# Order changes in a two-layer hybrid decoder step: a half-size product ahead of the ninth gate and up unit, sums and splits moved around the norms, index tiles and chunks reordered

## The chip, the cores and the metric

The kernel runs on one NeuronCore of a Trainium2 chip. The metric is the device time of one execution in microseconds (us). The engines are named TensorE (PE; its weight loads PEld), VectorE (DVE), ScalarE (ACT), GpSimd (POOL) and SyncE (SP), whose queue issues most DMAs.

## The reference, cut to what matters

One inference step of a decoder trunk with two layers. A prompt of 1024 tokens and 32 sample tokens go through it together: 1056 rows, d_model 1024, all float32. Each layer does this:

```
h = rmsnorm(x, g_pre_mix);  proj = h @ w_in          # 14 parts, among them the indexer's q, k and weights
C: index scores relu(qi . ki) summed over 4 heads, top 256 keys per query, attention over these
A, B, D: short convolution, dilated attention, chunked gate
x = x + rmsnorm(m @ w_o, g_post_mix)                 # m: the four mixers' outputs side by side
h = rmsnorm(x, g_pre_ffn)
x = x + rmsnorm((silu(h @ w_gate) * (h @ w_up)) @ w_down, g_post_ffn)     # d_ff = 2816 = 22 blocks of 128
```

## The kernel before

**Layout.** The activations lie transposed in SBUF, channels on the partitions, as 8 chunks (k) of 128 channels by 1056 tokens. The channel mixer (`channel`, from L2104) works in thirds (th) of 352 tokens. Each engine has its own program, written out by hand in order; only semaphores join them, so that a wait holds up all that stands behind it on its engine.

**Projection and index (`units`, L601).** The input projection is a list of units (g, n, th): block g of the columns, tile n of 128 tokens (n = 8 is the tile of the 32 sample tokens). The first 18 units are index tiles 0 to 4 (units 0 to 4), value tiles 0 to 2 (units 5 to 7), index tiles 5 to 8 (units 8 to 11) and value tiles 3 to 8 (units 12 to 17). The sample tile's unit is short: its sum over channels has been done beside an earlier unit, and one matmul (L747) adds up the parts. Behind each of the units 8 to 17 TensorE does one chunk of the index scores (`index_heads`, L780): `chunks` (L614) lists the queries' tile n with up to 512 keys, and the chunks of the tiles 2 to 7 are 384, 512, 512, 128, 512, 256, 512, 384, 512 and 512 keys wide. Four heads are four matmuls into four banks. ScalarE takes each through a relu (L968); VectorE multiplies it with the head's weight and adds it to the scores (L1150, L1153). A chunk's matmuls wait for all four relus of the chunk before it, and its relus wait for VectorE's four operations on the chunk before, one by one.
Each index unit is rotated by VectorE (`rotate`, L1111 to L1140) and transposed by TensorE (`turn`, L770) four units later. In layer 1 VectorE first computes the new x of the last 352 tokens (`new_x_left`, L1349 to L1357, eight pairs of operations), then small constants, then rotates unit 0.

**Output projection and norms.** Every float32 operand is split into a high part that the fast matmul format holds exactly (ScalarE copies it) and a rest (VectorE or GpSimd subtracts), and three products hi*lo, hi*hi and lo*hi replace one. ScalarE, VectorE and GpSimd split w_o and m chunk by chunk at the start (L2701, L3029, L2945). Each of the 8 blocks d of the result is 24 matmuls (L2443) in a bank of its own. ScalarE's `keep` squares and copies a block (L2674, L2677), GpSimd adds the squares up (`add_y`, L2929), TensorE sums them over the partitions (`mix_sum_1`), ScalarE takes the root (`root`, L2683), VectorE the reciprocal (`invert`, L3033), scales and adds to x (L3047, L3051). Then the same again for the norm ahead of the FFN: `square_x` (L2688), `add_x` (L2936), `mix_sum_2` (L2447), `root`, `invert`, then for each k the scaled h (L3059), its high part (`split_h`, L2693) and its rest (L3063). All of this is laid out in time against the mix of the next third.

**Gate and up units.** Behind the mix come 12 units n = 0 to 11 of 24 matmuls (blocks 0 and 1 of the FFN as gate and up, `seq`, L2227): units 0 to 7 are thirds 0 and 1, units 8 to 11 are third 2. The weights come with `load` (L2281), `split_w` (L2697) and `rest_of_w` (L2940). Units 7 to 11 share banks with earlier ones (`unit_bank`). `silu` (L2741) and `multiply_up` (L3072) take them out.

**Half-size products.** The other 20 FFN blocks are done by a 7-product scheme: `product(q, pos)` (from L2533) multiplies sums of half-size weight blocks with sums of half-size activations (`comb_raw`, s5, s1, s2, s7, s6). Activation sums are made by VectorE (`sum_comb`, L3039), rounded by ScalarE (`round_comb`, L2755) and their rest taken by VectorE (L3077); weight sums likewise (`sum_weight` L3086, `round_weight` L2766, `rest_of_weight` L3130; the first seven rests are VectorE's). A product is 24 matmuls of 264 columns (L2547) and waits for its weight's rest, for a free bank and for its activation's rest. In the before all products stand behind unit 11.

Of the kernel before, what the change touches and what calls it, by code (L numbers as in the profile page):

```python
# [6 lines left out]
ALU = mybir.AluOpType  # L7
ACT = mybir.ActivationFunctionType
AX = mybir.AxisListType
F32 = mybir.dt.float32  # L10
# [29 lines left out]
KC = D // P  # L40
FC = FF // P
NS = DB * DT
TILES = SEQ // P + 1
PT = SEQ // P
# [466 lines left out]
def mix_in(c, st):  # L511
# [89 lines left out]
    units = [(g, n, 0) for g, tiles in ((IX, range(T0)), (CV, range(T1)), (IX, range(T0, TILES)), (CV, range(T1, TILES))) for n in tiles]  # L601
# [12 lines left out]
    chunks = [(n, a, min(512, (n + 1) * P - a)) for n in range(TOPK // P, PT) for a in range(0, (n + 1) * P, 512)]  # L614
    HC = PAST // 512
# [56 lines left out]
    with nc.Block() as block:  # L672
# [430 lines left out]
        def _(dve):  # L1103
# [245 lines left out]
            def new_x_left():  # L1349

                dve.reciprocal(rstd_y, rstd_y).then_inc(left_inv, 1)
                dve.wait_ge(left_inv, 1)
                for k in range(KC):
                    dve.scalar_tensor_tensor(out=c.xT[:, k, left], in0=c.xT[:, k, left], scalar=g_y[:, k:k + 1], in1=rstd_y,
                                             op0=ALU.mult, op1=ALU.mult).then_inc(left_scaled, 1)
                    dve.wait_ge(left_scaled, k + 1)
                    dve.tensor_tensor(c.xT[:, k, left], c.xT[:, k, left], hT[:, k, left], ALU.add).then_inc(left_x, 1)  # L1357
# [35 lines left out]
            for i in range(NU):  # L1393
                g, n, th = units[i]
                if i in rope_at:
                    rotate(i)
# [682 lines left out]
def channel(c, st):  # L2079
# [149 lines left out]
    unit_bank = lambda n: n if n < 7 else (0, 1, 7, 2, 3)[n - 7]  # L2229
# [47 lines left out]
    with nc.Block() as block:  # L2277
        @block.sync
        def _(sp):
            def load(j):  # L2280
                sp.dma_start(w_raw[j][:, :, :], sources[j]).then_inc(w_in[j], 16)  # L2281
# [56 lines left out]
            load(3)  # L2338
            for k in (K1, K2):
                sp.wait_ge(x_done, 2 * KC + k.stop)  # L2340
                sp.dma_start(xpark[:, k, of(2)], xT[:, k, of(2)]).then_inc(parked[2], 16)
            load_pair(0)
# [97 lines left out]
        def _(pe):  # L2440
# [58 lines left out]
            for n, (j, th) in enumerate(seq):  # L2499
                user = bank_user(n)  # L2500
                if user is None:
                    d = unit_bank(n)
                    pe.wait_ge(m_sq, 2 * KC + d + 1)
                    pe.wait_ge(mix_kept, 2 * KC + d + 1)
                    if d == 7:
                        pe.wait_ge(m_root, 6)
                else:
                    pe.wait_ge(mul if up(user) else sg_done, nth[user])
                if th == 0:
                    pe.wait_ge(w_lo_done, j + 1)  # L2510
                for k in range(KC):
                    if j == 0:
                        pe.wait_ge(h_lo, KC * th + k + 1)
                    ins = terms(unit_bank(n), w_hi[j][:, k, :], w_lo[j][:, k, :], act_hi[:, k, of(th)], act_lo[:, k, of(th)], k == 0, k == KC - 1)
                ins.then_inc(mm, 1)
                if n == 1:
                    mix_sum_1(2)
                if n == 6:
                    mix_sum_2(2)
# [30 lines left out]

            for q in range(NQ):
                for pos in range(7):
                    product(q, pos)
# [110 lines left out]
        def _(act):  # L2664
# [51 lines left out]
            keep(1, 5)  # L2716
            keep(1, 6)
            root(2)
# [15 lines left out]
            keep(2, 6)  # L2734
            split_h(1, 4, 5, 6, 7)
# [6 lines left out]

            split_w(1)
            root(5)
            split_w(2)
            silu(0)
            silu(1)
            split_w(3)
            square_x(2, *range(KC))
            root(6)  # L2750
            split_h(2, *range(KC))
# [15 lines left out]

            def keep_product(q, pos):
# [13 lines left out]
            round_comb("s5")  # L2782
# [3 lines left out]
            for m in range(3):  # L2786
                round_weight(m)
# [135 lines left out]
        def _(pool):  # L2923
# [18 lines left out]
            for k in range(KC):  # L2942
                if k:
                    pool.wait_ge(wo_hi_done, k)
                pool.tensor_tensor(wo_lo[:, k, :], wo_raw[:, k, :], wo_hi[:, k, :].bitcast(F32), ALU.subtract).then_inc(wo_lo_done, 1)  # L2945
# [16 lines left out]
            add_y(2, 4, 5, 6, 7)  # L2962
            rest_of_w(1)
            rest_of_w(2)
# [59 lines left out]
        def _(dve):  # L3024
# [15 lines left out]

            dve.wait_ge(g_in, 64)
            for th in range(3):
                invert(2 * th + 1)
# [34 lines left out]

            def sum_weight(m):
                e, src = m % NT, weight(m)  # L3080
                if len(src) == 1:
                    return
                dve.wait_ge(w2_in[m // 7 % 2], 32 * (m // 14 + 1))
                if m >= NT:
                    dve.wait_ge(p_mm, m - NT + 1)
                dve.tensor_tensor(t_raw[e][:, :, :], *src).then_inc(t_sum, 1)  # L3086
# [40 lines left out]
            def rest_of_weight(m):  # L3127
                e, src = m % NT, weight(m)
                dve.wait_ge(t_hi_done, m + 1)
                dve.tensor_tensor(t_lo[e][:, :, :], t_raw[e][:, :, :] if len(src) > 1 else src[0], t_hi[e][:, :, :].bitcast(F32),  # L3130
                                  ALU.subtract).then_inc(t_lo_done, 1)

# [3 lines left out]
            sum_weight(0)  # L3136
            sum_weight(1)
# [5 lines left out]
            rest_of_weight(0)  # L3143
# [139 lines left out]
```

## Time and profile before

| | us |
|---|---|
| runs | 3017.43, 3017.16, 3014.57 (median 3017.16) |
| the profiled execution | 3017.33 |
| its span, first to last instruction | 3015.2 |
| TensorE busy in it | 2916.3 |
| mean granted clock of TensorE | 0.992 |

The profiled execution's own time is 2.1 us over its span, and 0.2 us over the median of the runs. Lines (L...) are lines of the kernel before. PE, DVE, ACT and POOL are the engines as above; a time in square brackets behind a row is how long the engine sat idle before it and what released it.

### The profile page before, as it was taken

To read this page: it belongs to the slowest core of one execution; us is meant where nothing else is said; L and a number is where in the kernel's file an instruction comes from. 1 tells how busy PE (TensorE), PEld (TensorE's weight loads), DVE (VectorE), ACT (ScalarE), POOL (GpSimd) and SP (SyncE) were. 2 spreads that over 40 slices of the span, in tenths; PEclk is the share of its full clock that TensorE was granted. 3 is DMA by queue.
4 is the path that set the end of the run, shared out by engine and by line. 5 is a ranking of instruction groups with operands and counts; after the bars stand their busy time and mean duration, and the time that the engine had idled before them with its cause. 6 is when DMAs were issued, how large, how long until landed. Compare 5 with 4: busy or idle time off the path is not lost. (4 is left out here: it accounts for less than half of the span.)

```text
span 3015.2 us, 53292 instructions
## 1 busy us (share of the span) xinstructions
PE 2916.3 (97%) x20746; PEld 2541.2 (84%) x20746; DVE 1783.4 (59%) x3508; ACT 1371.4 (45%) x2618; POOL 1119.2 (37%) x846
## 2 busy tenths in 40 slices
PE   8999999999999999999999999998999999999998
PEld 6777756559999999999977777665699999999998
DVE  5579675546865455444555896754578554554551
ACT  4367525555543333444333765354645333334442
POOL 3003031215346656554700110313152555564442
PEclk9999999999999999999999999999999999999999
DMA  5120225553222222667621112356523222236763
GB/s 181 43 65 29 96 89 183 194 187 126 84 76 86 75 82 77 193 183 221 177 71 46 38 46 96 125 174 204 196 63 102 86 65 78 86 98 202 212 195 115
DMA packets 392242, 357.58 MB, mean 119 GB/s; under 512 B 33601, under 2 KB 354010, under 8 KB 391994
## 3 DMA queue, kind: packets, MB, share of 16 engines
q1 hardware_dynamic: 371514, 282.86, 30.9%
q0 software_dynamic: 20480, 71.32, 7.0%
q8 instruction: 167, 2.74, 0.4%
q14 instruction: 81, 0.66, 0.1%
HBM read 299.66 MB, written 54.44 MB: 117 GB/s over the span
## 5 line engine op out<-in xcount | busy, mean ns | idle before, releaser
L750 PE MATMUL ps<-w_in_slots,hT 128*128 128x256 f32 (+1 forms) x2048 | 446.8, 374 | 3.8 <-PEq L214 2.1
L750 PEld LDWEIGHTS ps<-w_in_slots,hT 128*128 128x128 f32 x2048 | 373.0, 192 | 59.1 <-issue 12.8
L2971 POOL TENSOR_TENSOR t_lo<-t_raw,t_hi 128x512 fp32r<-128x512 f32 x190 | 257.0, 1353 | 308.1 <-ACT t_hi L2766 219.0
L2443 PE MATMUL ps<-a_lo,wd_hi 128*128 128x352 f32 x1056 | 345.8, 327 | 5.8 <-DVE a_lo L3120 5.3
L2443 PE MATMUL ps<-a_hi,wd_hi 128*128 128x352 f32 x1056 | 340.5, 322 | 0.0
L2443 PE MATMUL ps<-a_hi,wd_lo 128*128 128x352 f32 x1056 | 340.1, 322 | 0.0
L2994 POOL TENSOR_TENSOR wd_lo<-wd_raw,wd_hi 128x1024 fp32r<-128x1024 f32 x96 | 212.2, 2217 | 210.1 <-ACT wd_hi L2814 209.9
L3086 DVE TENSOR_TENSOR t_raw<-w_pair,w_pair 128x512 f32<-128x512 f32 x120 | 130.6, 1088 | 268.0 <-PE ps L2547 268.0
L2547 PE MATMUL ps<-s_lo,t_hi 128*128 128x264 f32 x960 | 273.4, 285 | 0.0
L2547 PE MATMUL ps<-s_hi,t_lo 128*128 128x264 f32 x960 | 273.2, 285 | 0.0
L2547 PE MATMUL ps<-s_hi,t_hi 128*128 128x264 f32 x960 | 272.8, 284 | 0.0
L2766 ACT ACTIVATE t_hi<-t_raw 128x512 fp32r<-128x512 f32 x200 | 126.1, 633 | 258.0 <-DVE t_raw L3086 258.0
L2547 PE MATMUL ps<-x_comb,t_hi 128*128 128x264 f32 x1280 | 235.5, 285 | 2.2 <-DVE t_lo L3130 2.2
L753 PE MATMUL ps<-hT,w_in_slots 128*128 128x352 f32 x768 | 229.7, 460 | 0.0
L1205 DVE TENSOR_SCALAR_CACHE_REDUCE mask_c<-score,sel_cand 128x1024 bf16<-128x1024 f32 x248 | 219.1, 939 | 0.4
L2814 ACT ACTIVATE wd_hi<-wd_raw 128x1024 fp32r<-128x1024 f32 x144 | 140.5, 982 | 172.1 <-DMA wd_raw<-in_w_down 162.5
L753 PEld LDWEIGHTS ps<-hT,w_in_slots 128*128 128x128 f32 x768 | 145.1, 190 | 80.9 <-issue 1.6
L2443 PEld LDWEIGHTS ps<-a_lo,wd_hi 128*128 128x128 f32 x1056 | 198.5, 188 | 9.1 <-DVE a_lo L3120 7.0
L2547 PEld LDWEIGHTS ps<-x_comb,t_hi 128*128 128x128 f32 x1280 | 197.8, 188 | 3.1 <-DVE t_lo L3130 3.1
L2443 PEld LDWEIGHTS ps<-a_hi,wd_hi 128*128 128x128 f32 x1056 | 198.6, 188 | 1.3
L2443 PEld LDWEIGHTS ps<-a_hi,wd_lo 128*128 128x128 f32 x1056 | 198.6, 188 | 0.0
L2547 PE MATMUL ps<-act_lo,t_hi 128*128 128x264 f32 x640 | 181.5, 284 | 1.0 <-ACT sg L2780 1.0
(424 smaller groups left out, 7065.2 us busy)
## 6 DMA issues: line engine op xcount, KB each, us to landing
wd_raw<-in_w_down SPq DMA_DIRECT2D x192, 192.0 KB, 3.0
wd_raw<-in_w_down SPq DMA_DIRECT2D x96, 256.0 KB, 3.4
a_in<-apark SPq DMA_DIRECT2D x132, 176.0 KB, 3.9
w_pair<-in_w_gate SPq DMA_DIRECT2D x40, 512.0 KB, 5.2
w_pair<-in_w_up SPq DMA_DIRECT2D x40, 512.0 KB, 5.1
w_in_slots<-in_w_in SPq DMA_DIRECT2D x18, 1024.0 KB, 5.4
apark<-a SPq DMA_DIRECT2D x40, 264.0 KB, 2.1
apark<-t_up SPq DMA_DIRECT2D x40, 264.0 KB, 4.0
```

The lines of the kernel that those rows point to most:

```text
L750: ins = pe.matmul(ps[:m, bank[i], 0:w], hT[:, k, cols(n)], W[:, g % 2, k, 0:w], start=(k == 0), stop=(k == KC - 1))
L753: ins = pe.matmul(ps[:, bank[i], 0:TH], W[:, g % 2, k, n * P:(n + 1) * P], hT[:, k, th * TH:(th + 1) * TH], start=(k == 0), stop=(k == KC ...
L1205: return dve.tensor_scalar(junk[x], score[x], value, None, ALU.is_ge, ALU.add, accum_out=acc)
L2443: ins = pe.matmul(bank(b), w, x, start=first and i == 0, stop=end and i == 2)
L2547: ins = pe.matmul(ps[:, b + h, 0:QT], w[:, k, :], x[:, k, h * QT:(h + 1) * QT], start=opens and k == 0 and i == 0, stop=closes and k == HK ...
L2766: act.activation(t_hi[e][:, :, :], t_raw[e][:, :, :] if len(src) > 1 else src[0], ACT.Copy).then_inc(t_hi_done, 1)
L2814: act.activation(wd_hi[u % 2][g][:, :, :], wd_raw[u % 2][:, a:b, :], ACT.Copy).then_inc(wd_hi_done, 1)
L2971: pool.tensor_tensor(t_lo[e][:, :, :], t_raw[e][:, :, :] if len(src) > 1 else src[0], t_hi[e][:, :, :].bitcast(F32), ALU.subtract).then_in ...
L2994: pool.tensor_tensor(wd_lo[u % 2][:, a:b, :], wd_raw[u % 2][:, a:b, :], wd_hi[u % 2][g][:, :, :].bitcast(F32), ALU.subtract).then_inc(wd_l ...
L3086: dve.tensor_tensor(t_raw[e][:, :, :], *src).then_inc(t_sum, 1)
```

## The change

- The sample tile's value unit moves from unit 17 to unit 14, and the chunks 2 and 3 of the index scores change places (128 keys behind unit 10, 512 behind unit 11).
- In layer 1 `rotate(0)` moves from behind `new_x_left` to between its fifth and sixth pair.
- GpSimd's first rest of w_o waits for VectorE's first rest of m.
- `mix_sum_2(0)` moves ahead of the last chunk of block 6 in the second third, and `root(2)` ahead of `keep(1, 6)`.
- `split_w(1)` moves into the middle of `split_h(1, ...)`, and `rest_of_w(1)` ahead of `add_y(2, 7)`.
- `load_pair(0)`, the first pair of FFN weights for the products, moves ahead of the last third's parking.
- `sum_comb("s5")` moves ahead of the last third's first norm (`invert(5)`) and its rounding ahead of `square_x(2, ...)`; in its old place stand `sum_weight(0)` and `sum_weight(1)`. `round_weight(0)` moves to behind `root(6)`, `rest_of_weight(0)` to behind `invert(6)`.
- `product(0, 0)` stands ahead of unit 8, and the banks of units 7 to 11 become 2, 3, 7, 4, 5.

```diff
@@ units and chunks
-... (IX, range(T0, TILES)), (CV, range(T1, TILES))) for n in tiles]
+... (IX, range(T0, TILES)), (CV, (3, 4, PT, 5, 6, 7))) for n in tiles]
+    chunks[2], chunks[3] = chunks[3], chunks[2]
@@ new_x_left (layer 1)
                 for k in range(KC):
+                    if k == 5:
+                        rotate(0)
-                if i in rope_at:
+                if i in rope_at and not (l and i == 0):
                     rotate(i)
@@ channel
-    unit_bank = lambda n: n if n < 7 else (0, 1, 7, 2, 3)[n - 7]
+    unit_bank = lambda n: n if n < 7 else (2, 3, 7, 4, 5)[n - 7]
@@ sync
             load(3)
+            load_pair(0)
             for k in (K1, K2):
                 sp.wait_ge(x_done, 2 * KC + k.stop)
                 sp.dma_start(xpark[:, k, of(2)], xT[:, k, of(2)]).then_inc(parked[2], 16)
-            load_pair(0)
@@ tensor
+                        if (th, d, k) == (1, 6, KC - 1):
+                            mix_sum_2(0)
                         if (th, d, k) == (2, 6, 3):
                             mix_sum_2(1)
                         ins = mix(d, k, th)
...
-                    if (th, d) == (1, 6):
-                        mix_sum_2(0)
...
             for n, (j, th) in enumerate(seq):
+                if n == 8:
+                    product(0, 0)
...
-                for pos in range(7):
+                for pos in range(0 if q else 1, 7):
                     product(q, pos)
@@ scalar
             keep(1, 5)
+            root(2)
             keep(1, 6)
-            root(2)
             split_w(0)
...
             keep(2, 6)
+            split_w(1)
             split_h(1, 4, 5, 6, 7)
             keep(2, 7)
...
-            split_w(1)
             root(5)
             split_w(2)
             silu(0)
             silu(1)
             split_w(3)
+            round_comb("s5")
             square_x(2, *range(KC))
             root(6)
+            round_weight(0)
             split_h(2, *range(KC))
...
+                if (q, pos) == (0, 0):
+                    act.wait_ge(mm, len(seq))
...
-            round_comb("s5")
             silu(4)
             silu(5)
             round_comb("s1")
-            for m in range(3):
+            for m in range(1, 3):
                 round_weight(m)
@@ gpsimd
             for k in range(KC):
                 if k:
                     pool.wait_ge(wo_hi_done, k)
+                else:
+                    pool.wait_ge(m_lo, 1)
...
-            add_y(2, 4, 5, 6, 7)
+            add_y(2, 4, 5, 6)
             rest_of_w(1)
+            add_y(2, 7)
             rest_of_w(2)
@@ vector
             for th in range(3):
+                if th == 2:
+                    dve.wait_ge(m_mm, 3 * KC)
+                    sum_comb("s5")
                 invert(2 * th + 1)
...
                 if th == 2:
                     dve.wait_ge(x_add, 3 * (KC - 1))
-                    sum_comb("s5")
+                    sum_weight(0)
+                    sum_weight(1)
                 invert(2 * th + 2)
+                if th == 2:
+                    rest_of_weight(0)
...
             multiply_up(0)
             multiply_up(1)
             sum_comb("s1")
-            sum_weight(0)
-            sum_weight(1)
             dve.wait_ge(mm, 9)
             sum_weight(2)
             multiply_up(2)
             multiply_up(3)
             rest_of_comb("s5")
-            rest_of_weight(0)
             dve.wait_ge(mm, 11)
             sum_comb("s2")
```

The functions `bank_free`, `product`, `sum_weight` and `rest_of_weight` are moved up unchanged, so that they stand ahead of their first use.

## Rows read from the trace of the kernel before

**Rows 1.** the page: busy us of each engine, share of the span, instructions

```profile
PE 2916.3 (97%) x20746; PEld 2541.2 (84%) x20746; DVE 1783.4 (59%) x3508; ACT 1371.4 (45%) x2618; POOL 1119.2 (37%) x846
```

**Rows 2.** the view of waits for TensorE: line, releaser, total us, times, longest

```profile
PE ps L2443 <- POOL w_lo L2940: 2.7, 2, 1.4
...
PE ps L2469 <- DVE act_lo L3029: 2.3, 2, 1.3
...
PE ps L2443 <- ACT mix_rstd L2683: 1.7, 2, 0.9
```

**Rows 3.** timeline, layer 0, units 10 to 12: start, length, operation [idle]

```profile
71.55 2.50 DVE L1153 SCALAR_TENSOR_TENSOR score<-vn,wi,score 128x512 f32<-128x512 f32 x3
...
73.34 2.06 ACT L968 ACTIVATE vn<-ps 128x512 f32<-128x512 f32 x4 [0.79 <-PE ps L780]
...
75.55 0.50 PE L780 MATMUL ps<-xT 32*128 32x128 f32 x8 [1.88 <-ACT vn L968]
...
75.99 0.33 PE L770 MATMUL ps<-ident,stage 128*128 128x128 f32 x1
```

**Rows 4.** timeline, layer 0, units 13 to 18

```profile
85.90 0.71 PE L780 MATMUL ps<-xT 32*128 32x256 f32 x8
...
86.68 1.21 ACT L968 ACTIVATE vn<-ps 128x256 f32<-128x256 f32 x4 [0.29 <-PE ps L780]
...
100.74 0.62 PE L747 MATMUL ps<-sample_part,sum_heads 128*32 128x256 f32 x2
...
103.09 1.14 PE L780 MATMUL ps<-xT 32*128 32x512 f32 x8 [1.73 <-ACT vn L968]
```

**Rows 5.** stretches around unit 12, layers 1 and 0 (third-last: granted clock)

```profile
1561.00:1570.00 9.00, 8.29 (x52) 5.09 (x53) 5.35 (x18) 2.87 (x12) 0.00 (x0) 0.81 0.39 115
74.00:83.00 9.00, 7.45 (x55) 5.08 (x56) 6.38 (x25) 4.45 (x14) 2.25 (x3) 1.00 0.32 82
```

**Rows 6.** timeline, layer 1, first turn, unit 4

```profile
1531.50 0.19 DVE L1127 TENSOR_TENSOR rope<-stage,rope_i 128x40 f32<-128x40 f32 x1
...
1532.28 0.16 DVE L1140 COPY wi<-stage 128x4 f32<-128x4 f32 x1
...
1532.50 0.33 PE L770 MATMUL ps<-ident,stage 128*128 128x128 f32 x1 [1.47 <-DVE wi L1140]
```

**Rows 7.** timelines of GpSimd and VectorE, layer 1, start of the output projection

```profile
2172.01 7.67 POOL L2945 TENSOR_TENSOR wo_lo<-wo_raw,wo_hi 128x1024 fp32r<-128x1024 f32 x3 [61.31 <-DMA ki_in<-in_cache_v_c,page_rows]
...
2172.02 8.04 DVE L3029 TENSOR_TENSOR act_lo<-mT,act_hi 128x352 fp32r<-128x352 f32 x3 [0.32 <-PEq L1635]
```

**Rows 8.** timeline, layer 1, end of the second third's d = 6

```profile
2232.13 0.76 PE L2447 MATMUL ps<-y_even,ones 128*128 128x352 f32 x2
...
2233.04 0.56 ACT L2683 ACTIVATE mix_rstd<-ps,eps 128x352 f32<-128x352 f32 x1
```

**Rows 9.** timeline, layer 1, last third's mix to the third gate and up unit

```profile
2274.70 1.17 DVE L3063 TENSOR_TENSOR act_lo<-xT,act_hi 128x352 fp32r<-128x352 f32 x2
...
2277.43 0.75 PE L2447 MATMUL ps<-mix_acc,ones 128*128 128x352 f32 x2
...
2282.88 2.42 POOL L2940 TENSOR_TENSOR w_lo<-w_raw,w_hi 128x1024 fp32r<-128x1024 f32 x1 [0.70 <-ACT w_hi L2697]
...
2282.99 2.70 DVE L3051 TENSOR_TENSOR xT<-xT,y_even 128x352 f32<-128x352 f32 x1
```

**Rows 10.** timeline, layer 1, last third's second norm and h

```profile
2295.12 2.13 POOL L2936 TENSOR_TENSOR y_even<-y_even,y_even 128x352 f32<-128x352 f32 x2
...
2298.84 0.75 PE L2447 MATMUL ps<-y_even,ones 128*128 128x352 f32 x2
...
2309.36 1.17 DVE L3063 TENSOR_TENSOR act_lo<-xT,act_hi 128x352 fp32r<-128x352 f32 x2
```

**Rows 11.** the chain that ended last, layer 1: five gate and up units

```profile
2279.54 19.46 PE ps L2443 x120
```

**Rows 12.** busy time, unit 11's middle to product 6: PE, PEld, DVE, ACT, POOL

```profile
2322.80:2341.80 19.00, 17.90 (x144) 17.37 (x143) 18.99 (x16) 8.51 (x10) 0.00 (x0) 1.00 0.27 75
```

More of the change, by code:

```diff
@@ L600, in mix_in @@
     T0, T1 = 5, 3
-    units = [(g, n, 0) for g, tiles in ((IX, range(T0)), (CV, range(T1)), (IX, range(T0, TILES)), (CV, range(T1, TILES))) for n in tiles]
+    units = [(g, n, 0) for g, tiles in ((IX, range(T0)), (CV, range(T1)), (IX, range(T0, TILES)), (CV, (3, 4, PT, 5, 6, 7))) for n in tiles]
     for g in range(CQ, len(blocks)):
@@ L2494, in _ @@
                         mix_sum_1(th - 1)
-                    if (th, d) == (1, 6):
-                        mix_sum_2(0)
[L2499 to L2519, printed above, removed]
             def bank_free(q, pos):
@@ L2549, in product @@
                 ins.then_inc(p_mm, 1)
+            for n, (j, th) in enumerate(seq):
+                if n == 8:
+                    product(0, 0)
+                user = bank_user(n)
+                if user is None:
+                    d = unit_bank(n)
+                    pe.wait_ge(m_sq, 2 * KC + d + 1)
+                    pe.wait_ge(mix_kept, 2 * KC + d + 1)
+                    if d == 7:
+                        pe.wait_ge(m_root, 6)
+                else:
+                    pe.wait_ge(mul if up(user) else sg_done, nth[user])
+                if th == 0:
+                    pe.wait_ge(w_lo_done, j + 1)
+                for k in range(KC):
+                    if j == 0:
+                        pe.wait_ge(h_lo, KC * th + k + 1)
+                    ins = terms(unit_bank(n), w_hi[j][:, k, :], w_lo[j][:, k, :], act_hi[:, k, of(th)], act_lo[:, k, of(th)], k == 0, k == KC - 1)
+                ins.then_inc(mm, 1)
+                if n == 1:
+                    mix_sum_1(2)
+                if n == 6:
+                    mix_sum_2(2)
             for q in range(NQ):
-                for pos in range(7):
+                for pos in range(0 if q else 1, 7):
                     product(q, pos)
@@ L2741, in silu @@
                 act.activation(sg_first[:, j // 2, of(th)], bank(unit_bank(n)), ACT.Silu).then_inc(sg_done, 1)
-            split_w(1)
[L2744 to L2751, printed above, removed]
             def round_comb(n):
@@ L2766, in round_weight @@
                 act.activation(t_hi[e][:, :, :], t_raw[e][:, :, :] if len(src) > 1 else src[0], ACT.Copy).then_inc(t_hi_done, 1)
+            root(5)
+            split_w(2)
+            silu(0)
+            silu(1)
+            split_w(3)
+            round_comb("s5")
+            square_x(2, *range(KC))
+            root(6)
+            round_weight(0)
+            split_h(2, *range(KC))
             def keep_product(q, pos):
                 act.wait_ge(p_mm, 7 * q + pos + 1)
+                if (q, pos) == (0, 0):
+                    act.wait_ge(mm, len(seq))
                 if q:
@@ L2944, in _ @@
                     pool.wait_ge(wo_hi_done, k)
+                else:
+                    pool.wait_ge(m_lo, 1)
                 pool.tensor_tensor(wo_lo[:, k, :], wo_raw[:, k, :], wo_hi[:, k, :].bitcast(F32), ALU.subtract).then_inc(wo_lo_done, 1)
@@ L3039, in sum_comb, with sum_weight, rest_of_weight @@
                 dve.tensor_tensor(comb_raw[n][:, :, :] if n in s_at else comb_raw[n], x, z, op).then_inc(comb_sum, 1)
+            def sum_weight(m):
+                e, src = m % NT, weight(m)
+                if len(src) == 1:
+                    return
+                dve.wait_ge(w2_in[m // 7 % 2], 32 * (m // 14 + 1))
+                if m >= NT:
+                    dve.wait_ge(p_mm, m - NT + 1)
+                dve.tensor_tensor(t_raw[e][:, :, :], *src).then_inc(t_sum, 1)
+            def rest_of_weight(m):
+                e, src = m % NT, weight(m)
+                dve.wait_ge(t_hi_done, m + 1)
+                dve.tensor_tensor(t_lo[e][:, :, :], t_raw[e][:, :, :] if len(src) > 1 else src[0], t_hi[e][:, :, :].bitcast(F32),
+                                  ALU.subtract).then_inc(t_lo_done, 1)
             dve.wait_ge(g_in, 64)
             for th in range(3):
+                if th == 2:
+                    dve.wait_ge(m_mm, 3 * KC)
+                    sum_comb("s5")
                 invert(2 * th + 1)
@@ L3077, in rest_of_comb @@
                 dve.tensor_tensor(lo, raw, hi.bitcast(F32), ALU.subtract).then_inc(comb_lo_done, 1)
[L3079 to L3086, printed above, removed]
             def finish_pair(q, pos):
@@ L3125, in rest_of_down @@
                 dve.tensor_tensor(wd_lo[u % 2][:, a:b, :], wd_raw[u % 2][:, a:b, :], wd_hi[u % 2][2][:, :, :].bitcast(F32), ALU.subtract).then_inc(wd_lo_dve, 1)
[L3127 to L3131, printed above, removed]
             multiply_up(0)
```

## The prediction

> **What bounds the kernel now.** I read the page first: TensorE is busy 97% of the span, VectorE 59%, GpSimd 37% [rows 1]. So only TensorE's 99 us of idle and its time at half clock can be won. The waits for TensorE come next: rests of w that it waits for, rests of m, roots [rows 2]; those of the index scores stand in the timelines [rows 3, 4]. Then the timelines around each edited place [rows 6 to 10], the granted clock [rows 5], and last the chain and the busy time behind the mix, which say who is the bound there [rows 11, 12]. The reader is to see small stalls of 0.5 to 1.9 us, most of them in both layers, and that the work around each is tightly packed. All terms are differences of TensorE's time. The sum is made against the profiled execution, 3017.33, which lies 0.2 above the median of the runs and 2.1 above its span.
>
> **Index chunks (both layers).** Now the 512-key heads stand behind unit 10, the 128-key ones behind unit 11. The latter wait 1.88 for the last relu of the former (73.34 + 2.06 = 75.40, and TensorE starts at 75.55, so 0.15 from relu to matmul) [rows 3]. Swapped, the small heads run first. Their last relu waits for VectorE's fourth operation on the chunk before, which ends at 71.55 + 2.50 = 74.05; a 256-key relu lasts 1.21 / 4 = 0.30 [rows 4], a 128-key one less. So the last small relu ends at about 74.3, the large heads start at 74.5 and take 1.1 (a 512-key row has 1.14). They end at 75.6, where the next turn now starts at 75.99: gain 0.4. Its bounds are 0 and the whole 1.88.
>
> The sample tile's unit is 0.62 long and now stands behind unit 16; there the next heads wait 1.73. It moves behind the 256-key chunk [rows 4]. Those heads start at 85.90 and their relus end at 86.68 + 1.21 = 87.89. TensorE, with 0.71 of heads and 0.62 of unit, is ready at 87.23, and waits until 88.0: 0.7 of idle in place of 1.73, gain 1.0. A full unit takes its old place and covers the relus there. Bounds: 0 and 1.73. Together 1.4 a layer, **2.8** in two. VectorE's and ScalarE's work is the same; only its order changes.
>
> **Rotate of unit 0 (layer 1).** TensorE's turn of unit 4 waits 1.47 for the last operation of the rotation, which runs from 1531.50 to 1532.44 (0.94) [rows 6]. It now runs ahead of the last three pairs of the new x. The stall goes; late next are the left tokens' squares, by 0.94, which TensorE takes up more than 1 us behind the turn. I take **1.5**, bounds 0.5 (the squares eat 0.94) and 1.5.
>
> **The clock.** The stretch around unit 12 in layer 1 has a granted clock of 0.81, the same in layer 0 has 1.00 [rows 5]: part of it ran at 1.2 instead of 2.4 GHz, and 0.19 of 9.0 us is 1.7 lost, of which I count 1.6, as some lay in idle. It follows the 1.88 of idle. Layer 0 has the same idle and kept its clock, so the fall hangs on how idle adds up nearby. With the wait down to about 1.5, and 1.47 gone in the same layer, I expect it to stay up: **1.6** gained. Bounds: 1.6 gained, or the fall stays or goes elsewhere, as it costs now (0) or once more (1.6 lost).
>
> **GpSimd's first wait (mixer, both layers).** At the start of the output projection GpSimd and VectorE take turns: three rests of w_o take 7.67, three of m 8.04 beside them [rows 7]; a rest that VectorE takes alone lasts 1.17 / 2 = 0.59 [rows 9]. TensorE waits 2.3 in both layers, 1.3 at most, for the first rest of m [rows 2]. With GpSimd held back that rest is there after 0.55, and TensorE does not wait for it. But the whole of GpSimd's queue starts 0.55 later, and the next matmuls want its second rest of w_o, 2.4 + 2.6 behind its start: at 2172.0 + 0.55 + 5.05 = 2177.6. Now those matmuls start once the second rest of m is done (2172.0 + two thirds of 8.04 = 2177.4). So 1.3 of stall moves 3 us back, and TensorE is **0.15** later. Bounds: 1.3 gained, 0.55 lost.
>
> **Sum and root one chunk earlier.** The sum over x's squares starts at 2232.13 and lasts 0.76; the root starts at 2233.04 and ends at 2233.60 [rows 8]. TensorE then waits 0.85 in each layer [rows 2]. Ahead of the last chunk (3 matmuls of 19.46 / 120 = 0.162 [rows 11]) the sum starts 0.49 earlier, and the root no longer has `keep(1, 6)` ahead of it. The root then ends about 0.2 behind the chunk: gain **0.64**, bounds 0 and 0.85.
>
> **w's second split earlier.** TensorE waits up to 1.4 a layer for the rest of w behind unit 1 [rows 2], which now is taken only behind the third's last `add_y`. Moved into the middle of `split_h(1)`, it is in time. Its price: a GpSimd operation of 2.42 held a VectorE subtraction for 2.70 [rows 9] in place of 0.59. Now it lands in VectorE's chain of scaled h and rests of third 1, in which TensorE has about 1 us of slack; unit 1 ends 1.4 later, and that eats the 1.4. `add_y(2, 7)` stands behind it, so the sum that now starts at 2277.43 [rows 9] comes some 0.4 later again: **0.45 lost**. Bounds: 1.4 gained if the chain has the slack, 2.4 lost.
> The Trainium skill ("SBUF — State Buffer", Who interferes with whom) says that a VectorE instruction with two SBUF inputs and a GpSimd instruction that reads SBUF share a port, that who issues first holds it for the whole instruction, and that the other blocks. The trace agrees (2.70 under 2.42). It speaks against this edit; without such blocking the sum would hold 1.4 gained here.
>
> **Sums of activations and weights.** `sum_comb` s5 (2.4) goes into VectorE's pause between the last rest of third 1 (2274.70 + 1.17 = 2275.87) and the next reciprocal, about 2.9: cost nothing. Its cover gone, it delays the last third's norm. That norm's chain ends with GpSimd's adds at 2297.25, and TensorE takes the sum at 2298.84 [rows 10], so there is 1.6 of slack; what the earlier edits make it late (0.45 and up to 1.4 more) just fits: 0, bound 0.8 lost. Moving `load_pair(0)` on SP puts the parking behind two more DMA issues: 0.
>
> **The half-size product ahead of unit 8.** 24 matmuls at 17.90 / 144 = 0.124 are 3.0 us [rows 12]. They fill TensorE's idle between unit 7 and the first h of the last third. But unit 8 runs at the pace of VectorE's chain of h and its rests, which ends at 2309.36 + 1.17 = 2310.5 [rows 10], and `rest_of_weight(0)` now stands ahead of that chain: 0.6 later. Behind it TensorE has fewer matmuls before it needs the products' weights, whose sums and rests are VectorE's. There VectorE is busy 18.99 of 19.00 us [rows 12]: it is the bound, TensorE's 3.0 become a wait for it, and of VectorE's work one rest has moved ahead, in place of a pause. I take **0.6 lost**. Bounds: 2.9 gained (TensorE is the bound behind unit 8), 1.5 lost.
>
> **Sum.** Mixer: 0.15 − 0.64 + 0.45 + 0.6 = 0.56, rounded to 0.6 a layer, 1.2 lost in two. With −2.8, −1.5 and −1.6: **−4.7**, and 3017.33 − 4.7 = 3012.6. About 0.2% (6.0 us) is what a measurement of this kernel can tell from no change: below 3011.1 is faster, above 3023.2 slower.
>
> **Rivals.**
> - *VectorE is not held up.* The blocked rests fall between GpSimd's operations or have slack: w's split gives 1.4, the first wait costs nothing. Mixer −0.64 − 1.4 + 0.6 = −1.4 a layer: −2.8 − 1.5 − 1.6 − 2.8 = −8.7, **3008.6**. For it: VectorE is idle 41% of the span. Against: 2.70 under 2.42 in this very stretch. Chance 0.17.
> - *The product pays in full.* TensorE, not VectorE, bounds what follows unit 8: 2.9 gained in place of 0.6 lost is 3.5 a layer, −4.7 − 7.0: **3005.6**. Against: 18.99 of 19.00. Chance 0.06.
> - *The clock falls all the same*, there or elsewhere in the layer: 1.6 worse, **3014.2**. For it: layer 0 had the same idle and no fall, so the idle before it does not decide alone. Chance 0.18.
> - *Slower: the last third's norm is behind.* One more GpSimd operation (2.42) gets in front of its chain, through w's early rest and `add_y` behind it: 2.4 a layer, +4.8 − 4.7: **3017.4**; with a second operation 3022.3. It decides from the point where the chain is more than 1.6 late at 2298.84; from 2.9 a layer lost in the mixer on, the kernel is slower. For it: the slack is nearly used up in my sum. Against: the gate and up units ahead of the sum leave TensorE its work meanwhile. Chance 0.09, of it 0.04 beyond 3023.2.
>
> **How the numbers follow.** The forecast has 0.50 and, by the bounds of its terms, runs from 3010 to 3015.5, a fifth of it below 3011.1. Faster: 0.10 + 0.15 + 0.06 = 0.31. Slower: 0.04. The rest, 0.65, lies within 0.2%. The range of 3008 to 3018 leaves out the full-paying product, the end of the slower case, and the tails.
>
> **What would show it.** The heads' waits (1.88, 1.73) become about 1.5 and 0.7; the turn's 1.47 is gone; around unit 12 of layer 1 the clock reads 1.00. TensorE's wait for the first rest of m is gone and a wait of about 1.3 for a rest of w_o stands behind it. The root's wait falls to 0.2. VectorE's subtractions in the third's chain show one of 2.4 to 2.7 under w's rest, and the wait for that rest is gone. The product starts in TensorE's former pause, and later products wait about 3 us more for t_lo. Wrong I am if the products behind unit 11 start earlier by more than 1 us, if the last third's second sum starts later than 2300 less the gains of the front, or if a clock fall turns up in a new place.

## The result, and the profile after

The change makes the kernel slower: 3036.12 us, the median of four runs (3033.59 to 3038.55), against 3017.3 before (3014.57 to 3020.82). The ratio is 1.0065, with an interval of 1.0052 to 1.0077, so 19 us were lost where 4.7 were to be gained. The profiled execution took 3036.97, with a span of 3034.9.

The page first: the busy times, beside those of before [rows 1].

```profile
PE 2923.4 (96%) x20746; PEld 2547.7 (84%) x20746; DVE 1787.0 (59%) x3508; ACT 1372.1 (45%) x2618; POOL 1120.0 (37%) x846
```

TensorE does the same 20746 matmuls. Of the 19.7 us that the span grew, 7.1 are busy time (2923.4 − 2916.3: the same matmuls, more of them at half clock) and the other 12.6 idle. Where the idle is, the waits for TensorE say at once (line, releaser: total us, times, longest). Lines are now those of the changed kernel; L2446, L2450 and L2527 are L2443, L2447 and L2547 of before, L3102 is `multiply_up`.

```profile
PE ps L2446 <- DVE a_raw L3102: 24.0, 2, 12.0
...
PE ps L2446 <- DVE a_lo L3141: 5.5, 6, 1.8
...
PE ps L2527 <- DVE s_lo L3107: 4.0, 2, 2.0
PE ps L781 <- ACT vn L969: 3.7, 4, 1.5
...
PE ps L2446 <- POOL wo_lo L2953: 1.1, 1, 1.1
...
PE ps L2446 <- DVE act_lo L3093: 0.7, 4, 0.2
PE ps L2446 <- ACT mix_rstd L2686: 0.5, 2, 0.3
```

The first row stands in no view of before: 12.0 us in each layer in which TensorE waits for a product of `multiply_up`. The waits of before for w_lo and for the first rest of m [rows 2] are gone, as forecast. The timeline of layer 1 shows what the long wait is (start, length, engine, line, operation, idle before and releaser). TensorE:

```profile
2319.15 0.66 PE L2446 MATMUL ps<-act_lo,w_hi 128*128 128x352 f32 x1 [12.02 <-DVE a_raw L3102]
2319.61 0.49 PE L2446 MATMUL ps<-act_hi,w_hi 128*128 128x352 f32 x1
2319.90 0.49 PE L2446 MATMUL ps<-act_hi,w_lo 128*128 128x352 f32 x1
...
2324.89 0.36 PE L2446 MATMUL ps<-act_hi,w_hi 128*128 128x352 f32 x1
2325.09 0.32 PE L2446 MATMUL ps<-act_hi,w_lo 128*128 128x352 f32 x1
2325.24 0.33 PE L2446 MATMUL ps<-act_lo,w_hi 128*128 128x352 f32 x1
...
2325.73 0.28 PE L2527 MATMUL ps<-act_lo,t_hi 128*128 128x264 f32 x1
```

and VectorE in the same stretch:

```profile
2306.26 1.29 DVE L3057 TENSOR_TENSOR t_raw<-w_pair 128x512 f32<-128x512 f32 x2 [1.92 <-POOL y_even L2942]
2307.76 2.35 DVE L3042 RECIPROCAL mix_rstd<-mix_rstd 128x352 f32<-128x352 f32 x1 [0.21 <-ACT mix_rstd L2686]
2310.15 0.69 DVE L3062 TENSOR_TENSOR t_lo<-t_raw,t_hi 128x512 fp32r<-128x512 f32 x1
...
2317.49 1.17 DVE L3093 TENSOR_TENSOR act_lo<-xT,act_hi 128x352 fp32r<-128x352 f32 x2
2318.58 0.95 DVE L3102 TENSOR_TENSOR a_raw<-ps,silu_first 128x352 f32<-128x352 f32 x2
```

The matmul at 2319.15 opens **unit 7**, the eighth, whose operands (h of the second third and w) had long been there. What it lacked was its bank. `unit_bank` now puts it into bank 2, where unit 2 lies. Unit 2 is an "up" unit, so its bank comes free only when `multiply_up(0)` has read it; that operation ends at 2319.10, half a microsecond after it began. It stands in VectorE's program behind the reciprocal and all 16 operations of the last third's chain of h. Before, unit 7 lay in bank 0, which ScalarE's `silu(0)` frees early (in layer 1 of before from 2281.04 on, and unit 7 starts at 2299.17). The diff moves it because `product(0, 0)`, now ahead of unit 8, takes banks 0 and 1. So TensorE stood from 2307.1 to 2319.1: unit 7, the product and unit 8 stand behind one another in its program, and the first of them could not start. It then began at half clock: its matmuls start 0.29 us apart (2319.61, 2319.90), and about 0.16 apart from 2325.09 on. Granted clock and busy time of that stretch, and of the stretch around unit 12 of layer 1 (third-last column: clock):

```profile
1570.00:1579.00 9.00, 7.79 (x60) 4.45 (x56) 7.66 (x25) 4.32 (x14) 0.00 (x0) 1.00 0.20 53
2319.00:2326.00 7.00, 6.85 (x27) 6.85 (x28) 2.79 (x3) 3.71 (x5) 0.00 (x0) 0.57 0.15 52
```

The second row has 0.57: 0.43 of 7.0 is 3.0 us lost to the clock, the 1.2 GHz level in most of the stretch. The Trainium skill ("TensorE: Matmul & The Clock Gate", Part 1) states that TensorE's clock is gated to half by default and that activity releases it. The trace agrees: after 12.0 of idle the next matmuls run at the lower level, as do those behind e7's 7.97, below.

A step is best priced by a stage. I took the time from the first matmul of the output projection to the first one of the down projection out of each trace, in layers 0 and 1:

| kernel | layer 0 | layer 1 |
|---|---|---|
| before | 563.9 | 561.8 |
| after | 576.2 | 575.3 |
| front edits alone (e4, the mixer is that of before) | 561.9 | 561.5 |

The stage takes 12.3 and 13.5 us more, 25.8 together. Between the two stages 4.6 come back in this trace (922.9 from the end of layer 0's to the start of layer 1's, in place of 927.5).

The two kernels that share a mixer (before, e4) differ by 2 us in layer 0. The difference lies at the stage's start, where before ran at half clock and e4 did not:

```profile
682.00:690.00 8.00, 6.96 (x28) 6.53 (x27) 8.00 (x4) 4.80 (x8) 7.99 (x4) 0.59 0.89 343
681.00:689.00 8.00, 6.72 (x41) 6.26 (x40) 8.00 (x4) 5.12 (x8) 8.00 (x4) 1.00 0.96 352
```

(The first row is before's, the second e4's.) Counted from the first matmul of the gate and up units on, past that place, the traces of before and e4 agree within 0.2: 464.1 and 464.0 in layers 0 and 1 of before, 464.1 and 464.0 in e4. The changed kernel has 478.1 and 478.0, 14.0 more a layer. Call this the stage's later part; it is the better scale for the small effects below.

### The profile page after: what moved, and what is told of

Its sections match the earlier page's. It is cut to its first block and busy times, and to the rows that moved or that the text cites. A ratio compares the mean times of both kernels' runs of the same rounds, so it can differ in the third digit from the quotient of the medians.

```text
span 3034.9 us, 53293 instructions
## 1 busy us (share of the span) xinstructions
PE 2923.4 (96%) x20746; PEld 2547.7 (84%) x20746; DVE 1787.0 (59%) x3508; ACT 1372.1 (45%) x2618; POOL 1120.0 (37%) x846
## 5 line engine op out<-in xcount | busy, mean ns | idle before, releaser
L2446 PE MATMUL ps<-a_lo,wd_hi 128*128 128x352 f32 x1056 | 345.8, 328 | 6.3 <-DVE a_lo L3141 5.5
L2446 PE MATMUL ps<-a_hi,wd_hi 128*128 128x352 f32 x1056 | 340.5, 322 | 0.0
L2446 PE MATMUL ps<-a_hi,wd_lo 128*128 128x352 f32 x1056 | 340.1, 322 | 0.0
L2527 PE MATMUL ps<-s_lo,t_hi 128*128 128x264 f32 x960 | 274.4, 286 | 5.1 <-DVE s_lo L3107 4.0
L2527 PE MATMUL ps<-s_hi,t_lo 128*128 128x264 f32 x960 | 273.9, 285 | 0.0
L2527 PE MATMUL ps<-s_hi,t_hi 128*128 128x264 f32 x960 | 273.5, 285 | 0.0
L2527 PE MATMUL ps<-x_comb,t_hi 128*128 128x264 f32 x1280 | 235.4, 284 | 1.1 <-DVE t_lo L3062 1.1
L2446 PEld LDWEIGHTS ps<-a_lo,wd_hi 128*128 128x128 f32 x1056 | 198.6, 188 | 9.6 <-DVE a_lo L3141 7.2
L2446 PEld LDWEIGHTS ps<-a_hi,wd_hi 128*128 128x128 f32 x1056 | 198.5, 188 | 1.3
L2527 PEld LDWEIGHTS ps<-x_comb,t_hi 128*128 128x128 f32 x1280 | 197.8, 188 | 1.6 <-DVE t_lo L3062 1.5
L2446 PEld LDWEIGHTS ps<-a_hi,wd_lo 128*128 128x128 f32 x1056 | 198.6, 188 | 0.0
L2527 PEld LDWEIGHTS ps<-s_lo,t_hi 128*128 128x128 f32 x960 | 181.6, 189 | 5.9 <-issue 4.3
```

Source lines behind the costliest of these rows:

```text
L2446: ins = pe.matmul(bank(b), w, x, start=first and i == 0, stop=end and i == 2)
L2527: ins = pe.matmul(ps[:, b + h, 0:QT], w[:, k, :], x[:, k, h * QT:(h + 1) * QT], start=opens and k == 0 and i == 0, stop=closes and k == HK ...
```

## The experiments

Time, ratio and interval are against the kernel before, measured beside them on the same chip: e1 to e4 (before at 3015.20), e5 to e8 (3015.59), e9 to e12 on another chip (3014.60).

**e1, the banks alone.**

```diff
--- before
-    unit_bank = lambda n: n if n < 7 else (0, 1, 7, 2, 3)[n - 7]
+    unit_bank = lambda n: n if n < 7 else (2, 3, 7, 4, 5)[n - 7]
```

> The kernel before with nothing but the new banks of units 7 to 11 (2, 3, 7, 4, 5). Theory A (unit 7 now lies in bank 2, which unit 2 gives up only when VectorE's first multiply_up has read it, and that stands in VectorE's queue behind the last third's whole chain of h): TensorE waits about 11.5 us ahead of unit 7 in each layer, starts at half clock behind it (3 us more), and gets back the 3.7 us that unit 8 now loses to the chain of h: 9 to 11 us a layer, 3035 to 3039 us. Theory B (the loss comes from the last third's norm, made late by the splits and sums that were moved): the banks alone cost nothing, 3017 us.

3036.64 us, ratio 1.0072 (1.0057 to 1.0087). One line of the change makes a loss as large as the whole. The wait has the size that the positions in VectorE's queue give (timeline of layer 1, TensorE, then VectorE):

```profile
2318.07 0.66 PE L2443 MATMUL ps<-act_lo,w_hi 128*128 128x352 f32 x1 [11.41 <-DVE a_raw L3072]
```

```profile
2317.50 0.95 DVE L3072 TENSOR_TENSOR a_raw<-ps,silu_first 128x352 f32<-128x352 f32 x2
```

**e2, all but the banks and the early product.**

```diff
--- after
-    unit_bank = lambda n: n if n < 7 else (2, 3, 7, 4, 5)[n - 7]
+    unit_bank = lambda n: n if n < 7 else (0, 1, 7, 2, 3)[n - 7]
-                if n == 8:
-                    product(0, 0)
-                for pos in range(0 if q else 1, 7):
+                for pos in range(7):
```

> The kernel after with the banks and the place of product(0, 0) as before, all other edits kept. Theory A: the wait of 12.0 for a_raw is gone in both layers and the rest is what was forecast for the other edits: 3011 to 3015 us. Theory B: the norm is still late, the kernel stays above 3030 us.

3011.97 us, ratio 0.9987 (0.9978 to 0.9996). The wait for a_raw is gone; theory B, that the late norm or another moved step makes the loss, has fallen.

**e3, the first two multiply_up earlier.** This keeps banks and product and changes only the place in VectorE's queue.

```diff
--- after, vector
                 if th == 2:
+                    multiply_up(0)
+                    multiply_up(1)
                     dve.wait_ge(x_add, 3 * (KC - 1))
                     sum_weight(0)
...
-            multiply_up(0)
-            multiply_up(1)
             sum_comb("s1")
```

> The kernel after, with multiply_up(0) and multiply_up(1) moved in VectorE's queue to ahead of its wait for the last third's sum of squares, where it is idle for 1.9 us. Theory A: banks 2 and 3 are free in time, the wait of 12.0 and the half clock behind it go in both layers, product(0, 0) runs in TensorE's pause: 3009 to 3015 us; VectorE is the bound behind unit 8. Theory B: a wait of the same size takes its place, 3030 us or more. If TensorE were the bound behind unit 8 and the product paid in full, it would be 3005 to 3007 us.

3013.68 us, ratio 0.9992 (0.9981 to 1.0002); once more as e10, below, 3009.40, ratio 0.9983 (0.9975 to 0.9992). In both the wait of 12.0 and the half clock behind it are gone, with the new banks still in use: not the banks cost time, but the place of their last reader in a queue. The product runs in the former pause, and yet e3 is no faster than e2; the stage's later part is 465.1 in both layers of e3, and 465.0 in both of e2.

**e4, the front edits alone.** The kernel before with the sample tile's unit, the two chunks and `rotate(0)` moved as in the change.

```diff
--- before
-    ... (CV, range(T1, TILES))) for n in tiles]
+    ... (CV, (3, 4, PT, 5, 6, 7))) for n in tiles]
+    chunks[2], chunks[3] = chunks[3], chunks[2]
...
                 for k in range(KC):
+                    if k == 5:
+                        rotate(0)
...
-                if i in rope_at:
+                if i in rope_at and not (l and i == 0):
                     rotate(i)
```

> The kernel before with the sample tile's unit, the two chunks and rotate(0) moved, nothing in the mixer. As forecast: 1.4 a layer for the index scores, 1.5 for the rotate in layer 1, and 1.6 if the clock no longer falls at unit 12 of layer 1: 3011.4 us, or 3013 if the clock falls all the same. A rival holds that these gains are taken back later by waits or falls of the clock: 3016 to 3018 us.

3012.70 us, ratio 0.9989 (0.998 to 0.9998): 3.3 gained of the 5.9 forecast, with an interval of 0.6 to 6.0, which holds the forecast too. More than half of the rotate's part is given back, 8 us later (timeline of e4, TensorE, first turn and left part):

```profile
1531.32 0.27 PE L771 MATMUL ps<-ident,stage 128*128 128x128 f32 x1
...
1535.45 3.62 PE L751 MATMUL ps<-w_in_slots,hT 128*128 128x256 f32 x16
1539.90 0.86 PE L892 MATMUL ps<-left_part,ones 128*128 128x352 f32 x2 [0.82 <-ACT left_part L1047]
```

The turn has no wait any more, but the left tokens' squares are late by what the rotation takes, and TensorE waits 0.82 for their sum. There was no such wait before. How long both waits are goes with the clock ahead of them. Where it had fallen before the turn (0.57 from 1521 to 1525 in before), TensorE's own work took longer, and the turn waits 1.47 or 1.48 without the edit (before, e1, e7) and the sum 0.82 to 0.87 with it (e4, e6, e10, e11). Where it had not (1.00 from 1517 to 1521 in e12), the turn waits 3.1 (e8, e12) and the sum 1.4 (e3, e5, e9). The sum's wait is 2.20 in e2 and absent in the changed kernel. This is the turn in e12, below:

```profile
1529.03 0.33 PE L771 MATMUL ps<-ident,stage 128*128 128x128 f32 x1 [3.15 <-DVE wi L1141]
```

**e5, VectorE's order behind unit 8.** e3 with two rests ahead of a wait.

```diff
--- e3, vector
             rest_of_comb("s5")
+            rest_of_weight(1)
+            rest_of_comb("s1")
             dve.wait_ge(mm, 11)
             sum_comb("s2")
-            rest_of_weight(1)
             multiply_up(4)
             multiply_up(5)
-            rest_of_comb("s1")
```

> The kernel of e3 (multiply_up early) with one more change of VectorE's order: rest_of_weight(1) and rest_of_comb(s1) stand ahead of its wait for the eleventh unit, not behind it. In e3 VectorE idles 2.5 us there, and TensorE then waits 0.6 and 2.0 for these rests. Theory A2 (the product's 3.0 us are lost only because VectorE's queue behind unit 8 is the bound): 2.0 to 2.6 us a layer come back, 4 to 5 us below e3, 3008 to 3010 us beside 3013.7 for e3. Theory B2 (TensorE's work or something else bounds it): as e3.

3008.96 us, ratio 0.9981 (0.9971 to 0.9991), 4.7 below e3, which was not measured beside it; e9 and e10, below, are the two side by side. VectorE in e3, layer 1, behind unit 8:

```profile
2312.04 2.35 DVE L3109 TENSOR_TENSOR s_lo<-s_raw,s_hi 128x2112 fp32r<-128x2112 f32 x1
2316.90 2.36 DVE L3048 TENSOR_TENSOR s_raw<-xT 128x2112 f32<-128x2112 f32 x1 [2.52 <-PE ps L2446]
2319.18 0.69 DVE L3062 TENSOR_TENSOR t_lo<-t_raw,t_hi 128x512 fp32r<-128x512 f32 x1
```

and in the kernel of e5 (the trace of its second run, e9):

```profile
2306.57 2.35 DVE L3109 TENSOR_TENSOR s_lo<-s_raw,s_hi 128x2112 fp32r<-128x2112 f32 x1
2308.84 0.68 DVE L3062 TENSOR_TENSOR t_lo<-t_raw,t_hi 128x512 fp32r<-128x512 f32 x1
2309.44 2.35 DVE L3109 TENSOR_TENSOR s_lo<-s_raw,s_hi 128x2112 fp32r<-128x2112 f32 x1
2311.71 2.35 DVE L3048 TENSOR_TENSOR s_raw<-xT 128x2112 f32<-128x2112 f32 x1
```

The pause of 2.52 is filled, and TensorE's waits of 0.6 and 2.0 for rests shrink to one of 0.6. The stage takes 560.1 and 560.9 in e5, 562.3 and 562.4 in e3; its later part 462.7 and 462.8, against 465.1 twice.

**e6, w's early split undone in e5.**

```diff
--- e5
+            split_w(1)
             root(5)
...
-            split_w(1)
             split_h(1, 4, 5, 6, 7)
...
-            add_y(2, 4, 5, 6)
-            rest_of_w(1)
-            add_y(2, 7)
+            add_y(2, 4, 5, 6, 7)
+            rest_of_w(1)
```

> The kernel of e5 with split_w(1) and rest_of_w(1) back in their old places. If w's early split is worth nothing, because GpSimd's operation holds up VectorE's chain of h for what it saves: within 1 us of e5. If it gains the whole wait of 1.4 a layer, this one is 2.8 us slower; if it loses 0.45 a layer, as forecast, this one is 0.9 us faster.

3009.43 us, ratio 0.9981 (0.997 to 0.9992): by the times the same as e5. The wait for w_lo is back, 3.1 and 3.0. In the trace it is not free: the stage's later part takes 464.3 and 463.9, 1.1 to 1.7 a layer more than in e5. The times, with intervals of some 3 us to either side, can't tell the 2.7 of two layers from nothing.

**e7, unit 8 in bank 3, unit 7 in its old bank.**

```diff
--- before
-    unit_bank = lambda n: n if n < 7 else (0, 1, 7, 2, 3)[n - 7]
+    unit_bank = lambda n: n if n < 7 else (0, 3, 7, 2, 4)[n - 7]
```

> The kernel before with the banks 0, 3, 7, 2, 4 for the units 7 to 11: unit 7 stays in bank 0, but unit 8 now waits for unit 3, which the second multiply_up takes out. Theory A: unit 7 runs in its old place, unit 8 stalls 8.0 us in place of 0.96 until that multiply_up, then runs in one piece: 4.4 us a layer, up to 7 with a half clock behind the wait; 3026 to 3031 us. If only unit 7's bank 2 mattered, 3017 us or what the kernel before takes on this chip.

3026.02 us, ratio 1.0043 (1.0027 to 1.006): 10.4 above its partner, where 9 to 14 were expected. The same mechanism at another unit, with a wait as long as the distance to `multiply_up(1)` in the queue:

```profile
2313.48 0.66 PE L2443 MATMUL ps<-act_lo,w_hi 128*128 128x352 f32 x1 [7.97 <-DVE a_raw L3072]
2313.94 0.49 PE L2443 MATMUL ps<-act_hi,w_hi 128*128 128x352 f32 x1
```

**e8, w's split early, alone.** The kernel before with the three lines of e6's diff the other way round.

> The kernel before with split_w(1), rest_of_w(1) and the last add_y(2, 7) moved, nothing else. Theory (the two engines block each other): TensorE's wait of 1.4 for w_lo is gone, but one VectorE operation in the third's chain of h lasts 2.4 to 2.7 us, unit 1 ends about 1.4 later, the sum over squares with it; 0 to +0.9 us in all. Rival (the chain has slack for it): 2.8 us faster.

3020.58 us, ratio 1.0017 (1.0007 to 1.0028): slower by 5, more than the 0.9 expected. The mechanism is as told: one VectorE operation in the chain of h of the second third is held up under GpSimd's.

```profile
2275.66 2.54 POOL L2940 TENSOR_TENSOR w_lo<-w_raw,w_hi 128x1024 fp32r<-128x1024 f32 x1
...
2276.00 2.58 DVE L3064 TENSOR_TENSOR act_lo<-xT,act_hi 128x352 fp32r<-128x352 f32 x1
```

and TensorE's first matmul of unit 8:

```profile
2308.45 0.40 PE L2443 MATMUL ps<-act_lo,w_hi 128*128 128x352 f32 x1 [1.78 <-DVE act_lo L3064]
```

The wait for w_lo is gone and unit 2 starts as far behind unit 0 as before (9.7 and 9.8), but the last third's norm is late by then: TensorE waits 1.78 ahead of unit 8 in place of 0.96, and the place in both traces (2308.45 and 2304.43, against 2282.39 and 2279.54 at unit 2) shows it 1.2 late there. The stage's later part is 1.0 to 1.1 longer in both layers (465.1 twice), 2.1 in all. The interval of the loss is 2.1 to 8.4 us, so 2.1 is at its edge; whether the edit costs more than that stays open. The profiled execution is 4.5 longer in span than that of before, but 1.7 of it lie ahead of layer 0's output projection (682.35 against 680.67), where the work is the same in both. So much the start of that stage differs between executions anyway: it is 680.72 in e1 and 682.07 in e7.

**e9 to e12, on one chip.** e9 is the kernel of e5, e10 that of e3. e11 is e2 with e5's order of rests, e12 is e5 with `rotate(0)` where it was before.

```diff
--- e2, vector (e11)
+            rest_of_weight(1)
+            rest_of_comb("s1")
             dve.wait_ge(mm, 11)
             sum_comb("s2")
-            rest_of_weight(1)
             multiply_up(4)
             multiply_up(5)
-            rest_of_comb("s1")
--- e5 (e12)
-                    if k == 5:
-                        rotate(0)
...
-                if i in rope_at and not (l and i == 0):
+                if i in rope_at:
```

> The kernel of e5 once more, beside e10 on the same chip. It should be 4 to 5 us faster than e10 if VectorE's queue behind unit 8 is the bound there.

> The kernel of e3 once more, as the partner of e9: 0 to 2 us below the kernel before.

> The kernel of e2 (banks and product(0, 0) as before) with e5's order of VectorE's rests. If the order alone makes the gain, as fast as e9. If the product ahead of unit 8 pays once VectorE no longer waits behind it, e9 is 3 to 5 us faster than this one, as 3.0 us of matmuls a layer go into a pause.

> The kernel of e5 with rotate(0) of layer 1 back behind new_x_left. The stall of 1.5 at the turn comes back, and the later wait for left_part (0.9 in e4) goes: 0.5 us slower than e9 by this account, 1.5 us slower by the forecast's term.

| kernel | us | ratio (interval) | stage, layers 0 and 1 | its later part |
|---|---|---|---|---|
| e9 | 3007.22 | 0.9974 (0.9962 to 0.9986) | 560.0, 560.1 | 462.7, 462.8 |
| e10 | 3009.40 | 0.9983 (0.9975 to 0.9992) | 563.2, 562.4 | 465.2, 465.2 |
| e11 | 3007.83 | 0.9971 (0.996 to 0.9982) | 562.5, 562.3 | 464.6, 464.3 |
| e12 | 3006.90 | 0.9977 (0.9968 to 0.9985) | 560.8, 560.1 | 462.8, 462.6 |

The order of the rests is worth 2.3 to 2.5 a layer by the later part (e9 against e10), as e3 and e5 have it (2.3 to 2.4). By the medians it is 2.2 for the whole kernel, not the 4 to 5 expected, and the intervals overlap. Without the early product the same order is worth 0.5 to 0.6 a layer (e11 against e2). The early product pays 1.5 to 1.9 a layer once VectorE no longer waits behind it (e9 against e11), half of its 3.0 of matmuls, and nothing with the old order (e3 against e2). The 3.4 that this makes for two layers does not show in the medians (0.6 apart, where 3 to 5 was expected for a product that pays); their intervals of 3 to 4 us to either side leave room for it, so for the time of the kernel it is not shown.

The rotate's new place is worth nothing that the medians show (e12 is 0.3 below e9, where it should have been 0.5 to 1.5 above), and they could not show 1.5. The kernel of e5 and e9 beats both kernels of the case: 0.9974 and 0.9981 of before.

## Why the prediction was wrong

**The step that failed** is the half-size product's. It weighed the product's 24 matmuls, the rest ahead of VectorE's chain and the tail behind unit 8, and it gave the new banks of units 7 to 11, which the diff brings in the same part, no price and no sentence. Of the 24 matmuls the forecast said: "They fill TensorE's idle between unit 7 and the first h of the last third". In fact unit 7 itself moved behind that chain. It could have been read ahead: the bank's last user is unit 2, an up unit, `multiply_up(0)` is its reader, and in VectorE's order it stands behind the chain that ends at 2310.5 [rows 10]. TensorE ends the sum ahead of unit 7 at 2298.84 + 0.75 = 2299.6; from there to the end of the chain at 2310.5 and of `multiply_up(0)`, half a microsecond more, is 11.4 us, and e1 waits 11.41. In its place: 12.0 of wait and 3.0 of half clock a layer, less what unit 8 no longer waits for h, which leaves 13.0 a layer (the stage's later part, 478.1 and 478.0 against 465.0 in e2). The term was put at 0.6 lost. The slower rival named a mechanism in the wrong queue (GpSimd's adds) with a price of 2.4 a layer.

**The index chunks** were right. The waits are now 1.48 and 0.51 in layer 0 and 1.21 and 0.51 in layer 1, where about 1.5 and 0.7 were forecast [rows 3, 4]:

```profile
72.58 1.14 PE L781 MATMUL ps<-xT 32*128 32x512 f32 x8 [1.48 <-ACT vn L969]
...
85.70 1.14 PE L781 MATMUL ps<-xT 32*128 32x512 f32 x8 [0.51 <-ACT vn L969]
```

From the first chunk's heads to the last one's is 36.27 and 36.00 in place of the 37.73 that layer 0 of before takes: 3.2 gained for two layers, 2.8 forecast.

**The rotate** was mis-sized: 1.5 was taken, and e4's trace, with the clock ahead of the turn as in before, leaves 0.65 (1.47 − 0.82). The lower bound of 0.5 named what did it, the left tokens' squares. Where the clock had not fallen, 1.7 is left (3.15 in e12, 1.42 in e9).

**The clock** is not shown to be an effect of the change. The fall around unit 12 of layer 1 is absent from the changed kernel (1.00 above), but e1 and e7, whose index part is that of before, lack it as well:

```profile
1560.00:1570.00 10.00, 8.12 (x63) 5.48 (x58) 8.68 (x30) 6.75 (x17) 0.00 (x0) 1.00 0.03 7
```

The row is e1's; in e8, with the same index part, the same stretch has 0.83. So it comes and goes between executions of the same work, and belonged into the range, not into the sum. Of the four traces with the old order of the index part two have it (before and e8), of the ten with the new order none; whether the new order makes it rarer stays open. Its size was right: the index chunks take 39.31 in layer 1 of before and 37.73 in e1, 1.6 more.

**GpSimd's first wait**: right. The start of the second chunk's matmuls moved from 2177.57 to 2185.49 (7.92) while the stage's start moved by 7.80: 0.12 lost, 0.15 forecast, with the wait of 1.07 for w_o's rest that was expected in place of 1.28.

**Sum and root**: right. 0.26 of wait is left of 0.85 [rows 2, 8], and TensorE is 0.78 earlier behind it (2240.88 − 2233.74 = 7.14 against 7.92). Forecast 0.64.

**w's second split**: the mechanism was right, its place of payment was not. The held operation is there:

```profile
2279.95 2.55 POOL L2946 TENSOR_TENSOR w_lo<-w_raw,w_hi 128x1024 fp32r<-128x1024 f32 x1
...
2280.29 2.59 DVE L3093 TENSOR_TENSOR act_lo<-xT,act_hi 128x352 fp32r<-128x352 f32 x1
```

It lasts 2.59 beside GpSimd's rest of w, which began 0.34 earlier. The rule of the Trainium skill that the forecast weighed ("SBUF — State Buffer", Who interferes with whom), that of the two the one issued later blocks, holds here again. Unit 2 starts level with before, not 0.45 late. The loss comes in unit 8, 1.2 in e8's layer 1, where the forecast had said that the last third's norm "just fits": its bound was 0.8. Alone the early split costs 1.0 to 1.1 a layer (e8). In the kernel of e5, where the product stands ahead of unit 8 and the wait for w_lo would be 3.0 in place of 1.4, it gains 1.1 to 1.7 (e5 against e6).

**VectorE as the bound behind unit 8**: right for the product as it was made: e3 is no faster than e2, and of the wait of about 3 us that was forecast behind the product e3 has 2.6 (0.58 and 2.00). But it was a matter of order and not of work. The 18.99 of 19.00 us that the forecast rested on [rows 12] are those of before; the change takes two weight sums and a rest out of VectorE's queue behind unit 8, and a pause opens there ahead of `sum_comb("s2")`: none in before, 1.25 us in e2, 2.52 in e3. e5 fills it.

Without the wait for the bank the total would have come out: e2 and e3 are at 3009 to 3014 us, 0.9983 to 0.9992 of before, where 3012.6 was forecast. In part that is luck, as not each of its terms stands: the clock's 1.6 is not shown, the rotate was put too high and the index chunks too low, and the intervals are as wide as the forecast gain.

## What to carry to other kernels

When a diff renumbers banks or buffers, write down for each new user the last reader of what lies there, the engine it runs on, and what stands ahead of it in that engine's program; the wait is the distance between the two, whatever the data dependences say. A step moved into an engine's pause pays only if the engine that feeds the next step has no wait of its own: look for a wait in the middle of that queue and put ready work ahead of it first. And a stretch at half clock that one execution shows belongs into the range until a second execution shows it too.

## What the runs showed of the hardware

After a wait of 12.0 us (the changed kernel, layer 1) TensorE ran its matmuls of 352 columns 0.29 us apart, the lower level, from 2319.15 to 2324.89 and about 0.16 apart, the higher one, from 2325.09; it did not stand still in between. The granted clock of 2319 to 2326 is 0.57. In e7, after a wait of 7.97, the lower level holds from 2313.48 to 2319.22, and the granted clock of 2313 to 2320 is 0.54. The 12.0 of wait thus cost 3.0 more, a quarter of the wait itself.

The falls elsewhere differ between executions of kernels whose work there is the same: around unit 12 of layer 1 the clock is 0.81 and 0.83 in before and e8, 1.00 in e1 and e7; in layer 0's attention, from 585 to 610 us, it is 1.00 in before and 0.80 in e1; at the start of layer 0's output projection it is 0.59 in before and 1.00 in e4, which makes the 2 us between their stages.

A VectorE subtraction of 128x352, 0.52 us by itself, took 2.58 and 2.59 us when a GpSimd subtraction of 2.54 and 2.55 us had begun 0.34 us before it (e8, the changed kernel).
